# Two of eight residual tiles on GpSimd, and the second layer's first weight blocks split in the first layer

## What was changed

Tiles 6 and 7 of each residual update are multiplied and added by GpSimd (`residual_last`), and VectorE does tiles 0 to 5. GpSimd waits for VectorE's reciprocal (`rt_inv`); who reads x waits for the signal of the engine that wrote the tile (`updated`). In GpSimd's order the first update stands ahead of the subtraction for the fourth weight block of the up projection, the second after the layer's last subtraction and ahead of those of the next layer. ScalarE's splits of the second layer's blocks 0, 1 and 2 are done in the first layer's down projection, where `split` ran past the end of the list before: the first two inside the last output tile, the third after that tile's gating and ahead of the root.

```diff
@@ -399,6 +399,12 @@
                 if un % FT == FT - 1:
                     return S["z_done"].h, z0 + ZD + un // FT + 1
                 return after("half_used", sum(u % FT != FT - 1 for u in range(7, un + 1, 8)), ago)
+
+            def updated(i, k, ago=0):
+
+                if k // 2 == KT // 2 - 1:
+                    return after("x_part", i + 1, ago)
+                return after("x_upd", (KT // 2 - 1) * i + k // 2 + 1, ago)
 
             def at_of(name, p, i):
 
@@ -465,7 +471,7 @@
                         sp.dma_start(prm[:, :], prm_d[old[0] + 1]).then_inc(S["prm_in"].h, 16)
                 turn[0] = DEPTH - 1
                 for i in range(KT // 2):
-                    sp.wait_ge(*after("x_upd", KT // 2 + i + 1))
+                    sp.wait_ge(*updated(1, 2 * i))
                     a = slice(2 * i * TP, (2 * i + 2) * TP)
                     sp.dma_start(x_out[:, a], xres[:, a]).then_inc(done, 16)
                 sp.wait_ge(done, 16 * (KT // 2))
@@ -1010,10 +1016,14 @@
                     def split(j):
 
                         if j >= len(SPLIT):
+                            if layer + 1 < DEPTH:
+                                turn[0] = layer + 1
+                                split(j - len(SPLIT))
+                                turn[0] = layer
                             return
                         b = SPLIT[j]
                         act.wait_ge(*block_in(b))
-                        if j >= 3 or layer:
+                        if j >= 3 or turn[0]:
                             act.wait_ge(*read_up(j - 3))
                         run(high(j), ring[:, slot(b) * 1024:(slot(b) + 1) * 1024], sig="w_hi")
 
@@ -1028,7 +1038,7 @@
                         act.wait_ge(S["x_in"].h, 16)
                     for k in range(KT):
                         if layer:
-                            act.wait_ge(*after("x_upd", KT // 2 + k // 2 + 1, 1))
+                            act.wait_ge(*updated(1, k, 1))
                         square_out(x[k], k, 0)
                     root(0)
 
@@ -1050,10 +1060,11 @@
                         mod_rows()
                     if layer:
                         act.dma_start(x_out, xres).then_inc(S["x_st"].h, 16)
-                    for j in range(2):
-                        split(j)
+                    if layer == 0:
+                        for j in range(2):
+                            split(j)
                     act.wait_ge(*after("mod_ready", 1))
-                    modulate(0, scale1, 0, 2)
+                    modulate(0, scale1, 0, None if layer else 2)
                     act.wait_ge(S["const_in"].h, 32)
 
                     def centre_tap(dst, zi, name, tile):
@@ -1327,7 +1338,7 @@
                         split(SO + m + 3)
                     root(1)
                     for k in range(KT):
-                        act.wait_ge(*after("x_upd", k // 2 + 1))
+                        act.wait_ge(*updated(0, k))
                         square_out(x[k], k, 2)
                     root(2)
                     modulate(1, scale2, 24)
@@ -1410,12 +1421,12 @@
 
                     def rstd_of(j):
                         dve.wait_ge(*after("rt_root", j + 1))
-                        recip(rstd, rstd)
+                        recip(rstd, rstd, "rt_inv")
                         L.settle()
 
                     def residual(first):
 
-                        for k in range(0, KT, 2):
+                        for k in range(0, KT - 2, 2):
                             y2 = work[:, first + k * TP:first + (k + 2) * TP].rearrange("p (k t) -> p k t", k=2)
                             x2 = xres[:, k * TP:(k + 2) * TP].rearrange("p (k t) -> p k t", k=2)
                             for s, _, a, b in STREAMS:
@@ -1828,8 +1839,25 @@
                         for j in range(sb_ + 10, sb_ + 13):
                             low(j)
 
-                    for j in range(2 + 10 * PAIRS + 3, len(SPLIT)):
+                    def residual_last(i, first):
+
+                        pool.wait_ge(*after("rt_inv", 2 * i + 2))
+                        k = KT - 2
+                        y2 = work[:, first + k * TP:first + KT * TP].rearrange("p (k t) -> p k t", k=2)
+                        x2 = xres[:, k * TP:KT * TP].rearrange("p (k t) -> p k t", k=2)
+                        for s, _, a, b in STREAMS:
+                            tt(y2[:, :, a:b], y2[:, :, a:b], rstd[:, a:b].unsqueeze(1).to_broadcast([P, 2, b - a]))
+                        L.settle()
+                        for s, _, a, b in STREAMS:
+                            tt(x2[:, :, a:b], x2[:, :, a:b], y2[:, :, a:b], ALU.add, sig="x_part" if s else None)
+
+                    for j in range(2 + 10 * PAIRS + 3, SU + 3):
                         low(j)
+                    pool.wait_ge(*after("x_ld", 16))
+                    residual_last(0, dead0)
+                    for j in range(SU + 3, len(SPLIT)):
+                        low(j)
+                    residual_last(1, (KT + 2 * FT) * TP)
 
 
         assert ZL % 2 == 0
```

More of the change, by code:

```diff
@@ L121 @@
             mod_ready=2, mrg_ready=KT, row_done=4, row_ready=4 + 3 * PAIRS, rt_root=4, sq_ready=4 * KT,
-            sq_used=2 * (KT - 1), sum_used=2 * (KT - 2), ss_done=4, w_hi=len(SPLIT), w_lo=2 * len(SPLIT), w_used=48, x_upd=KT,
+            sq_used=2 * (KT - 1), sum_used=2 * (KT - 2), ss_done=4, w_hi=len(SPLIT), w_lo=2 * len(SPLIT), w_used=48, x_upd=2 * (KT // 2 - 1), x_part=2, rt_inv=4,
             prm_in=16, pk_in=16 * PAIRS, out_k=32 * PAIRS, out_st=32 * PAIRS, x_ld=16)
@@ L342, in trunk @@
             til_ready tv_ready u_done u_ready v_step vt_done vt_ready w_hi w_lo w_used wm_done x_ld x_st wm_ready
-            x_init x_in cc_in const_in cleared x_ready x_upd xi_ready xt_done y_copied y_done yc_ready yroot_ready yv_done
+            x_init x_in cc_in const_in cleared x_ready x_part rt_inv x_upd xi_ready xt_done y_copied y_done yc_ready yroot_ready yv_done
             ysq_ready z_done zr_ready""".split()
```

## What the kernel has to compute

```python
def rmsnorm(x, g, eps=1e-6):
    xf = x.astype(F32)
    y = xf * lax.rsqrt(jnp.mean(xf * xf, axis=-1, keepdims=True) + eps)
    return (y * g.astype(F32)).astype(x.dtype)

def trunk_layer(x, m, lp, s_rwkv, s_ret, k_ctx, v_ctx, is_ctx):
    ...
    h = rmsnorm(x, lp['norm_mix_pre']) * (1.0 + sc1) + sh1
    z = h @ lp['w_in']
    ...
    x = x + g1 * rmsnorm(merged @ lp['w_out'], lp['norm_mix_post'])
    h2 = rmsnorm(x, lp['norm_ffn_pre']) * (1.0 + sc2) + sh2
    x = x + g2 * rmsnorm(conv_ffn(h2, lp['ffn_up'], lp['ffn_conv'], lp['ffn_down']), lp['norm_ffn_post'])
    return x, st_rwkv, st_ret, k_ctx, v_ctx
```

## The kernel as it stood

| | us |
|---|---|
| median of 3 runs (2011.45 to 2015.64) | 2012.44 |
| the profiled execution, its own time | 2013.39 |
| the profiled execution, its span | 2011.4 |
| TensorE busy | 1894.6 (94%) |
| VectorE busy | 1012.3 (50%) |
| ScalarE busy | 941.8 (47%) |
| GpSimd busy | 939.0 (47%) |
| VectorE's share of the chain that ended last | 11% |

### One profiled run, no edit

How to read it: one execution, slowest core, us unless ns; L and a number is a source line. 1 busy time by engine, 2 the same in 40 slices (tenths; PEclk the granted TensorE clock), 3 DMA queues, 4 the chain that set the end, 5 groups by cost and what they waited for, 6 DMA issues and landing times.

```text
span 2011.4 us, 42003 instructions
## 1 busy us (share of the span) xinstructions
PE 1894.6 (94%) x18074; PEld 1714.3 (85%) x18074; DVE 1012.3 (50%) x1516; ACT 941.8 (47%) x1766; POOL 939.0 (47%) x767
## 2 busy tenths in 40 slices
PE   6899999999999899999978999999999998999997
PEld 2887878787999879999968788788879997899996
DVE  3664756475612355553057566575655233555502
ACT  4554645454533454444355455454553334644432
POOL 1434335160666535656527062433526664466563
PEclk8999999999999999999989999999999998999998
DMA  7314142332434325444413241414234432343442
GB/s 293 111 48 148 55 135 79 108 106 89 133 121 124 114 66 176 168 168 130 124 73 126 67 127 56 137 55 138 76 99 156 121 122 84 97 124 125 126 126 73
DMA packets 65415, 231.54 MB, mean 115 GB/s; under 512 B 7376, under 2 KB 11856, under 8 KB 64592
## 3 DMA queue, kind: packets, MB, share of 16 engines
q1 hardware_dynamic: 59040, 215.21, 33.5%
q10 hardware_dynamic: 6192, 13.66, 1.9%
HBM read 223.58 MB, written 5.26 MB: 114 GB/s over the span
## 4 chain that ended last, share of the span: by engine, by line
PE 77%; DVE 11%; ACT 5%; POOL 3%; issue 2%; DMA 1%; ACTq 1%; SPq 0%; DVEq 0%; POOLq 0%
PE psz L482 55%; PE psw L482 20%; DVE work L1382 4%; ACT work L974 3%; POOL ringlo L1764 2%; DVE work L1391 2%; DMA ring<-in_w 1%; DVE part L1382 1%; ACT whi L974 1%; PE psz L490 1%; DVE rstd L1391 1%; PE psw L490 1%; DVE work L1385 1%; POOL work L1800 1%; DVE work L1388 0%
## 5 line engine op out<-in xcount | busy, mean ns | idle before, releaser
L1764 POOL TENSOR_TENSOR ringlo<-ring,whi 128x512 fp32r<-128x512 f32 x608 | 806.0, 1351 | 743.8 <-ACT whi L974 743.8
L482 PE MATMUL psz<-hhi,whi 128*128 128x386 f32 x1696 | 587.7, 347 | 20.6 <-POOL ringlo L1764 14.4
L482 PE MATMUL psz<-hlo,whi 128*128 128x386 f32 x1696 | 576.1, 340 | 0.0
L482 PE MATMUL psz<-hhi,ringlo 128*128 128x386 f32 x1696 | 575.1, 339 | 0.0
L974 ACT ACTIVATE whi<-ring 128x1024 fp32r<-128x1024 f32 x304 | 320.1, 1054 | 159.5 <-PE psz L482 126.2
L482 PE MATMUL psw<-work 64*64 64x64 f32 (+4 forms) x9024 | 345.5, 231 | 11.6 <-DVE work L1382 4.9
L482 PEld LDWEIGHTS psz<-hhi,whi 128*128 128x128 f32 x1696 | 320.0, 189 | 40.6 <-issue 25.9
L482 PE MATMUL psz<-part,whi 128*128 128x386 f32 x1344 | 346.8, 339 | 4.3 <-DVE work L1382 1.7
L482 PEld LDWEIGHTS psw<-work 64*64 64x64 f32 (+2 forms) x9024 | 292.3, 136 | 65.1 <-issue 47.7
L482 PEld LDWEIGHTS psz<-hlo,whi 128*128 128x128 f32 x1696 | 321.9, 190 | 2.3 <-issue 0.3
L482 PEld LDWEIGHTS psz<-hhi,ringlo 128*128 128x128 f32 x1696 | 320.0, 189 | 0.0
(11 more groups left out here) (107 smaller groups left out, 1724.7 us busy)
## 6 DMA issues: line engine op xcount, KB each, us to landing
ring<-in_w SPq DMA_DIRECT2D x400, 512.0 KB, 3.6
pk<-in_pk ACTq DMA_DIRECT2D x8, 832.0 KB, 4.6
const<-in_const SPq DMA_DIRECT2D x1, 1795.0 KB, 9.2
work<-in_x SPq DMA_DIRECT2D x1, 1544.0 KB, 6.5
work<-in_x ACTq DMA_DIRECT2D x1, 1544.0 KB, 8.6
out_x<-work ACTq DMA_DIRECT2D x1, 1544.0 KB, 5.1
work<-out_x ACTq DMA_DIRECT2D x1, 1544.0 KB, 10.6
out_x<-work SPq DMA_DIRECT2D x4, 386.0 KB, 2.3
```

Source lines behind the costliest of these rows:

```text
L482: ins = nc.tensor.matmul(out, a, b, start=start, stop=stop, skip_group_check=True)
L1764: L.do(G.tensor_tensor(out, a, b, op), S[sig] if sig else None)
```

## Timing with the edit

The kernel now needs 0.62% more time.

| | us |
|---|---|
| before, median of 6 runs (2011.45 to 2018.16) | 2012.33 |
| with the change, median of 6 runs (2023.03 to 2030.03) | 2025.51 |
| ratio, 95% interval | 1.0062 (1.0046 to 1.0078) |
| profiled execution with the change, its own time / its span | 2027.33 / 2025.5 |
| the span before | 2011.4 |

The change costs 13.2 us between the medians and 14.1 us between the spans of the two profiled executions.

A forecast was written before the change was run, and what follows sets the result against it. TensorE is busy for most of the span, so only the four residual updates and the entry into layer two can change the time; 2012.4 + 4.6 + 4 + 0.5 gives about 2021 us, range 2012 to 2027.

The forecast's parts named there:

- Taking two tiles off VectorE saves nothing ahead of a norm: Residuals feeding a norm: the last two tiles were in time before, so taking them off VectorE saves nothing.
- GpSimd's four passes cost 2.3 us after each output projection: Output-projection residuals: four GpSimd passes take about 4.6 us, VectorE's first pair ends near 4.3 instead of 2.0; 4.6 us together.
- At the entry of layer two six weight passes meet VectorE's second and third pair: Layer-two entry: VectorE's pairs end about 1034.5 instead of 1026.5, squares some 7.5 us later; net plus 4 us.
- the third split costs 0.5 us: Layer-two entry: the third early split, standing ahead of the root, adds 0.5 us.
- the freed normalisation gives back 4 us: Layer-two normalisation no longer meets the six passes: 2.9 us back for three passes, about 1.1 us for the next two.
- The end costs 0.5 us: Very end of the kernel: two tiles saved against contention, plus 0.5 us.
- The strongest rival: GpSimd's residual passes hardly delay VectorE; entry gains 3.5 us, end 2 us, giving 2007 us; chance of faster 0.2.

## Review

### Why the prediction came out as it did

The main cause of the 13.2 us: a two-input pass of VectorE and a pass of GpSimd hold each other up, and the change put GpSimd's passes beside the VectorE passes on which the chain depends. Two groups of passes do it. The first are GpSimd's own four passes at each update of x (a residual). With the tiles given away and the early splits left out the kernel took 2022.5 us, 9.5 us more than before, and with four such passes on columns that nobody reads, VectorE keeping all eight tiles, 2024.7 us. The second are the six subtractions for the next layer's first three weight blocks, which stood behind GpSimd's share at the second residual; that stretch took 23.6 us instead of 14.2. Moving those six passes ahead of GpSimd's share made it 16.8 us. In a kernel that gave no tiles away, holding the same six passes back until VectorE's passes began lengthened the stretch from 13.8 to 20.2 us and the kernel from 2010.8 to 2016.5 us. In the kernel before, the same six passes met the normalisation of layer two and made three VectorE passes 2.9 us longer, so that moving them is worth less on balance than the 6.8 us: the whole change was 3 us slower than the tiles alone, within the noise of the two totals.

The Trainium skill, "SBUF — State Buffer", section "SBUF: two separate sides", says that VectorE and GpSimd share a pair of ports as an exclusive lock, held for a whole instruction, which a VectorE operation with two SBUF inputs needs against a GpSimd operation that reads SBUF. The trace agrees on which passes meet: beside GpSimd three multiplications of VectorE took 4.40 us instead of 1.50, and the reciprocal, with one input, took 2.57 us with GpSimd at work and without. It does not agree on the size, if a pass is taken to hold the lock for all of its busy time: a VectorE pass of 0.50 us and a GpSimd pass of 1.24 us would take 1.74 us one after the other, and together they took 1.45 us.

Point by point:

- *Taking two tiles off VectorE saves nothing ahead of a norm, since squares and sums set the pace.* The saving came out as said, the reason only for the kernel before. With all eight tiles left on VectorE and GpSimd working on columns that nobody reads, the first residual took 16.12 us against 16.07 us with the tiles given away. But with the change VectorE set the pace: at the first residual the squares waited 2.1 us for its second pair of tiles and 0.9 us for its third, where before they had waited for it at the first pair alone.
- *GpSimd's four passes cost 2.3 us after each output projection, 4.6 us together.* The 2.3 us came out, though not by the steps that gave them. GpSimd's four passes took 5.1 us, not 4.6; VectorE's first pair ended after 4.0 us, not 4.3 (2.0 or 2.1 before), and the rest of the delay came with the second and third pair. The stretch took 16.06 us with the change, and 16.06 us again with dummy products that kept the granted clock at 1.00 through it, against 13.8 and 13.7 us at the third residual in the two kernels with all eight tiles on VectorE and no passes beside them (granted clock 0.75). But the kernel before took 14.64 and 14.73 us there, since its spell of lower clock (0.70 over that window) lasted into the later sums of squares. With the change it ended earlier, and another spell fell on the up projection: 0.61 in 3 us, where ten products came every 0.32 us, as at 1.2 GHz, instead of every 0.18 us, as at 2.4 GHz, just after TensorE had waited 2.1 us for a weight block, as it also had in the kernel before, at a clock of 1.00. So the loss was 1.4 and 1.3 us in the residuals and 1.5 us more in each FFN (without the third split, which belongs to the next point), 5.7 us instead of 4.6. The clock's part was not forecast.
- *At the entry of layer two six weight passes meet VectorE's second and third pair, the squares end 7.5 us later, the third split costs 0.5 us, the freed normalisation gives back 4 us: net plus 4.* This is the step that was mis-sized. The squares ended 8.3 us later, and the root behind them began 9.4 us later. VectorE's three pairs took 15.2 us where about 14 were forecast, and from the first square of the third pair to the root 5.15 us passed instead of 4.00 for the same four squares before, with the granted clock at 0.71 in that window (0.97 from 1027.4 to 1032, around those four squares, in the kernel before). The split cost 0.45 us, as forecast. The normalisation gave back 4.3 us up to the first result of layer two, but 2.4 us of it were gone four results later. Of these, 1.0 us went where nine small VectorE passes met GpSimd again (4.90 instead of 3.94 us), for which TensorE waited 4.3 us instead of 1.8. The other 1.5 us went to a lower clock in the product behind that wait: nine matmuls came every 0.32 us, where the same product had one every 0.18 us before. (The 4 us themselves were added up from 2.9 us for three passes and 1.1 us for the next two; in the trace each of those two was 1.1 us longer.) Together plus 7.8 us, not plus 4.
- *The end costs 0.5 us.* It cost 2.0: VectorE finished 0.9 us later after the last reciprocal, and the stores behind it took 1.0 us longer. SyncE issues the stores in a fixed order, so the store of GpSimd's two tiles, ready long before, went out last, right behind that of VectorE's last pair; no run tried it earlier. Two tiles fewer did help VectorE at the end (11.6 us of VectorE's work against 13.3 with GpSimd's passes added to all eight), but not as much as the passes cost.

The sum was 2021 us and the median 2025.5 us: direction and cause held, the size at the entry of layer two did not. In the profiled executions the entry of layer two was 3.8 us over the forecast, the end 1.5 and the two other residuals with their FFNs 1.1; that the unchanged part ahead of them came out 1.4 us faster, and hid some of this, was luck. The strongest rival, that GpSimd's passes hardly hold VectorE up (2007 us), is refuted by the kernel with GpSimd's passes on columns that nobody reads: 2024.7 us with nothing handed over.

What stays open: with the six passes moved ahead the kernel took 2022.5 us, only 3 us less than the change, though its second residual was 6.8 us shorter; how the 13.2 us divide between the residual passes and the moved weight passes, which the totals do not separate; and what decides where the lower clock lands.

### What to carry to other kernels

Before giving part of a vector update to GpSimd, look for a place in the trace where both engines do two-input passes and compare a pass there with the same pass alone; here the offload cost time in all four places. In three of them it delayed the first pair of tiles, the only one the chain had waited for; at the end it shortened VectorE's work, but by less than the passes beside it lengthened it. Look also at what GpSimd has queued behind the new work: pushing it back put six unrelated passes onto the critical update. The early preparation of the next layer's weights was the useful half (2010.8 us against 2013.0 us), and its passes were done before VectorE's began; held back until then, they made it 2016.5 us.

### What was not expected of the hardware

- A spell of lower granted clock stood near each residual, except at the first one of the kernel with dummy products, but not at the same place: over the window of the first residual it was 0.70 before and 0.82 with the change, and behind it 1.00 before and 0.61 for 3 us with the change. Where it fell on a dense projection it cost 1.5 us, on the sums of squares about 0.9 us (14.6 or 14.7 against 13.7 or 13.8 us), and where TensorE mostly waited nothing (16.06 us at a clock of 0.79 and of 1.00).
- Dummy products in the wait kept the clock at 1.00 through the first residual and the up projection, and yet the second residual, the third and the stretch between them became 0.6, 1.4 and 2.0 us longer than with the change, and the kernel took 2027.2 us.
- Putting GpSimd's six passes beside VectorE's changed VectorE's couples from 1.03 to 3.16 us while GpSimd's own six passes went only from about 7.4 (1.24 each alone) to 9.3 us: here the engine with the shorter passes lost more.
